# A q pair behind every six convolved blocks: reordering the input projections of a hybrid decoder layer

## The chip, the core and the metric

The kernel runs on one core of a Trainium2 chip. The metric is the device time of one execution in microseconds (us): 998.03 us as the median of three runs (997.76 to 998.39). Five engines work beside each other, each with its own in-order queue, and wait for one another by semaphores: PE (matrix products), DVE (VectorE), ACT (ScalarE), POOL (GpSimd) and SP, which issues the transfers. PE writes its results into eight PSUM banks of 128 x 512 numbers.

## The reference, cut to what matters

One decoder layer on 256 tokens of width 1024, and a final norm. The part that the change touches is the first one, where all input projections are made and two mixers use them:

```python
u = rms_norm(x)
z, xbc, dt, q, k, v, qi, ki, wi, g_ssm, g_att = split(u @ w_in)
# A: a state-space mixer
xbc = silu(causal_dwconv(xbc, conv_w, conv_b))     # 4 taps, 3072 channels: B, C (bc) and xs
xs, B, C = split(xbc)
dt = softplus(dt + dt_bias);  a_cs = cumsum(dt * a)
y  = ((C @ B.T) * exp(a_cs_t - a_cs_s) * causal) @ (xs * dt)      # by chunks of 128 tokens
# B: attention over the 64 keys that an indexer picks
score = sum_h wi_h * relu(qi_h @ ki.T);  keys = top_k(score, 64)
o = softmax(q @ k.T / 8 - slope * dist, over those keys) @ v
# then: merge of both, cross attention, a mixture of 32 experts (top 2), norm
```

## The kernel before, in words

The input projections are made in steps of 128 output columns. A step is 24 matmuls: eight slices of the contraction, three products each, because every fp32 operand is split into a high and a low part (`u_hi`, `u_lo`; `hi_w`, `lo_w`). Weights arrive in units of two steps (1 MB): SP loads `raw_w` into a ring of five (L430), ACT copies out the high part into a ring of three (`split_hi_through`, L606; it has to wait until PE has used the unit three before), and DVE subtracts to get the low part (`split_lo_through`, L925). Each engine works ahead by two units: at the first step of a unit it splits the unit two further on.

The steps run in one list: k, ki, tm (v, wi, dt), four qi, the 24 convolved blocks (bc0 to bc7, xs0 to xs15), eight q, sixteen z, sixteen g, and so on. A table gives each step its PSUM bank: a convolved block takes bank 0 to 3 by its position, every other step bank 0 or 1 by the parity of its number. Before PE starts a step, it waits until the step that used the bank last has been read (`bank_of`): for a convolved block until DVE has finished the convolution (`conv_done`), for the others until ACT has copied the bank out (`evac_act`).

A convolved block goes: PE's step, one tap on ACT into a buffer (L711), three taps on DVE (L1082 twice, L1083), SiLU on ACT (L701). In the kernel before, DVE also does, between these blocks from the thirteenth on, the rounds of the top-k search (`topk_round`: the eight largest of a row half, and their replacement, L1048 and L1049; sixteen rounds in all), the masks on C x B (`cb_out`, L1056 to L1058), and under the q steps the last rounds, the mask of the chosen keys, and the x products (x times dt, L1103), for which PE transposes x (L1636). POOL makes tiles of slope times distance plus mask (`albi_tile`, L540 and L541) for the score of each head, and normalises half of the probabilities (L549).

After q7 PE makes the first scores (L1572), and the z steps begin, with one pair of heads for each two steps: scores, softmax (DVE adds the tile and takes the maximum, ACT takes the exponentials, POOL and ACT normalise), transposes of the probabilities (L1658), values. The g steps follow, with one pair of state-space heads a step: exponents by DVE (L1178 to L1180), exponentials by ACT (`decays`, L782), the product with the masked C x B by POOL (L580), y by PE (L1663). Then come the merge, cross attention, and the experts, whose weights are loaded as slots of memory come free.

The bank table of the kernel before is this one:

```python
bank_no = [(n - CONV_0) % 4 if by_conv[n] else n % 2 for n in range(len(steps))]
```

Of the kernel before, what the change touches and what calls it, by code (L numbers as in the profile page):

```python
# [28 lines left out]
ALU = mybir.AluOpType  # L29
AXX = mybir.AxisListType.X  # L30

P = 128
# [28 lines left out]
def hybrid_block(nc, x, mem, norm_mix, w_in, conv_w, conv_b, dt_bias, a_log, d_skip, ssm_norm,  # L61
# [3 lines left out]
    with ctx:  # L65
# [87 lines left out]
        cacc = flat_work[:, 0:1024].rearrange("p (n w) -> p n w", n=4)  # L153
# [84 lines left out]
        cb_ready, cb_done = sem("cb_ready"), sem("cb_done")  # L238
        acs_ready, acs_hi, acs_done = sem("acs_ready"), sem("acs_hi"), sem("acs_done")
        vwd_turned = sem("vwd_turned")  # L240
        xt_ready, xdt_done = sem("xt_ready"), sem("xdt_done")
# [46 lines left out]
        def loop_place(j, o, off):  # L288
# [7 lines left out]
        steps = (["k", "ki", "tm"] + [f"qi{b}" for b in range(4)] + [f"bc{b}" for b in range(8)]  # L296
                 + [f"xs{b}" for b in range(16)] + [f"q{b}" for b in range(8)] + [f"z{b}" for b in range(16)]
# [8 lines left out]
        CONV_0 = STEP["bc0"]  # L306
        bank_no = [(n - CONV_0) % 4 if by_conv[n] else n % 2 for n in range(len(steps))]

        def wait_evac(eng, name_or_n):

            n = STEP[name_or_n] if isinstance(name_or_n, str) else name_or_n
            if by_dve[n]:
                eng.wait_ge(evac_dve, sum(by_dve[:n + 1]))
            elif by_conv[n]:
                eng.wait_ge(conv_done, n - CONV_0 + 1)
            else:
                eng.wait_ge(evac_act, sum(by_act[:n + 1]))
# [9 lines left out]

        units, LAST_STEP = [("kk", None, KT), ("tm", None, KT)], {"kk": "ki", "tm": "tm"}
        for kind, w, c0, n in (("qi", w_in, C_QI, 2), ("bc", w_in, C_B, 4), ("xs", w_in, C_XS, 8), ("q", w_in, C_Q, 4),
# [3 lines left out]
            for j in range(n):  # L333
# [166 lines left out]
        def _(pool):  # L500
# [50 lines left out]

            pool.wait_ge(consts, 2)
            pool.wait_ge(mask_ready, 1)
            pool.wait_ge(idx_ready, 4)
            albi_tile(0)
            albi_tile(1)
# [31 lines left out]
        def _(act):  # L588
# [107 lines left out]
            xbc = [f"bc{b}" for b in range(8)] + [f"xs{b}" for b in range(16)]  # L696

# [5 lines left out]
            def conv_last_tap(n, name):  # L703

                if name in FIRST_STEP:
                    split_hi_through(UN[FIRST_STEP[name]] + 2)
                act.wait_ge(proj_ready, CONV_0 + n + 1)
# [3 lines left out]
                nc.scalar.activation(cacc[:, n % 4, :], bank[bank_no[CONV_0 + n]][:, 0:SEQ], ACT.Identity,  # L711
                                     scale=cw[:, 3, ch:ch + 1], bias=cbias[:, ch:ch + 1]).then_inc(conv_tap, 1)

            act.wait_ge(prm_ready, 3)
            for n, name in enumerate(xbc):
                conv_last_tap(n, name)
                if n >= 1:
                    conv_out(n - 1)
                if n == 14:
                    act.wait_ge(acs_ready, 1)  # L720
                    nc.scalar.activation(acs_rows[:, :], bank[6][:, 128:384], ACT.Copy).then_inc(acs_hi, 1)

            for b in range(8):
                evac(f"q{b}", qT[:, b, :], scale=HEAD ** -0.5)
                if b == 1:
                    conv_out(23)


            def exps(b):
# [9 lines left out]
                last.then_inc(exp_done, 1)  # L739

# [14 lines left out]
            exps(0)  # L755
# [151 lines left out]
        def _(dve):  # L907
# [79 lines left out]

            dve.wait_ge(prm_tr, 1)
# [63 lines left out]
            def cb_out(g):  # L1052

                dve.wait_ge(cb_ready, g + 1)
                ps = bank[4 + g % 2]
                tt(cbm[:, g, 0:128], ps[:, 0:128], tri[:, :], ALU.mult)  # L1056
                nc.vector.tensor_copy(cbm[:, g, 128:256], ps[:, 128:256])
                tt(cbm[:, g, 256:384], ps[:, 256:384], tri[:, :], ALU.mult).then_inc(cb_done, 1)  # L1058

# [14 lines left out]
            for n in range(24):  # L1074
                if n % 2 == 0:
                    split_lo_through(UN["bc0"] + n // 2 + 2)
                dve.wait_ge(conv_tap, n + 1)
                ps, cbuf = bank[bank_no[CONV_0 + n]], cacc[:, n % 4, :]
                ch = n + 16 if n < 8 else n - 8
                for k in (2, 1):  # L1080
                    late = CONV_K - 1 - k
                    link(stt(cbuf[:, late:SEQ], ps[:, 0:SEQ - late], cw[:, k, ch:ch + 1], cbuf[:, late:SEQ], ALU.mult, ALU.add))  # L1082
                stt(cbuf[:, 3:SEQ], ps[:, 0:SEQ - 3], cw[:, 0, ch:ch + 1], cbuf[:, 3:SEQ], ALU.mult, ALU.add)\  # L1083
                    .then_inc(conv_done, 1)
                if n >= 12:
                    topk_round(n % 2)
                if n == 15:
                    decay_biases()
                if n in (14, 15, 18, 19):
                    cb_out((14, 15, 18, 19).index(n))  # L1090
            for j in range(4):
                split_lo_through(UN["q0"] + j + 2)
                if j < 2:
                    topk_round(0)
                    topk_round(1)
                if j == 1:

                    link(ts_(selm[:, :], isc[:, :], TAKEN, -1.0, ALU.is_equal, ALU.add))
                    stt(selm[:, :], selm[:, :], -NEG, caus[:, :], ALU.mult, ALU.add).then_inc(mask_ready, 1)
                for i in range(NT):  # L1100

                    dve.wait_ge(xt_ready, 2 * j + i + 1)
                    tt(xdt[:, i, 512 * j:512 * j + 512].rearrange("p (h c) -> p h c", c=HEAD),  # L1103
                       bank[2 + i][:, :].rearrange("p (h c) -> p h c", c=HEAD),
                       dt[:, i, 8 * j:8 * j + 8].unsqueeze(2).to_broadcast([P, 8, HEAD]), ALU.mult)\
                        .then_inc(xdt_done, 1)

# [18 lines left out]

            def sums(b):
# [17 lines left out]
            softmax_in(0)  # L1145
# [337 lines left out]
        def _(pe):  # L1483
# [110 lines left out]
            for b in range(8):  # L1594
                if b % 2 == 0:
                    w = use_unit(f"bc{b // 2}")
                fm_step(f"bc{b}", w, P * (b % 2), u_parts)
                if b == 0:
                    indexer(3)
            for b in range(16):  # L1600
                if b % 2 == 0:
                    w = use_unit(f"xs{b // 2}")
                fm_step(f"xs{b}", w, P * (b % 2), u_parts)
                if b == 3:

                    pe.wait_ge(dt_ready, 2)
                    mm(bank[6][:, 0:32], tri[:, :], dA[:, 0, :], start=True, stop=True)
                    mm(bank[6][:, 32:64], tri[:, :], dA[:, 1, :], start=True, stop=True)
                    mm(bank[6][:, 64:96], ones[:, :], dA[:, 0, :], start=True, stop=True)
                    for i in range(NT):  # L1610
                        left = dA_four[:, i, :, :].rearrange("p a h -> p (a h)")
                        last = mm(bank[6][:, P + P * i:2 * P + P * i], left, tri[:, :], start=True, stop=True)
                    last.then_inc(acs_ready, 1)
                if b in (5, 9):

                    pe.wait_ge(conv_silu, 8)
                    pe.wait_ge(idx_relu, 4)
                    for g in ((0, 1) if b == 5 else (2, 3)):
                        if g >= 2:
                            pe.wait_ge(cb_done, g - 1)  # L1620
                        mm(bank[4 + g % 2][:, 0:256], bc[:, g, 0:P], bc[:, 4 + g, :], start=True, stop=True)
                        mm(bank[4 + g % 2][:, 256:384], bc[:, g, P:SEQ], bc[:, 4 + g, P:SEQ], start=True,
                           stop=True).then_inc(cb_ready, 1)
            for b in range(8):
                if b % 2 == 0:
                    w = use_unit(f"q{b // 2}")
                fm_step(f"q{b}", w, P * (b % 2), u_parts)

                i, q = b % 2, b // 2
                pe.wait_ge(conv_silu, 8 + 4 * (q + 1))  # L1630
                if b >= 2:
                    pe.wait_ge(xdt_done, b - 1)
                else:
                    pe.wait_ge(conv_done, 23 + b)
                for c in range(4):
                    last = tp(bank[2 + i][:, P * c:P * c + P], ysT[:, 4 * q + c, P * i:P * i + P], ident[:, :])  # L1636
                last.then_inc(xt_ready, 1)


            def scores(b):  # L1640
                wait_evac(pe, f"q{b}")
                if b == 0:
                    pe.wait_ge(cb_done, N_GROUPS)
                else:
                    pe.wait_ge(sc_used, 2 * b)
                two_heads(qT, k2, b).then_inc(sc_ready, 1)

            def prob_transposes(b):
                for a in range(2):
                    pe.wait_ge((pn_ready, pn_odd)[a], b + 1)  # L1650
                    if b == 0:
                        pe.wait_ge(xdt_done, 8)
# [365 lines left out]
```

## Time and profile before

| | |
|---|---|
| median of three runs | 998.03 us (997.76 to 998.39) |
| the profiled execution, and its span | 998.65 us, 996.9 us |
| PE busy | 913.2 us (92%) |
| DVE busy | 448.2 us (45%) |
| ACT busy | 307.6 us (31%) |
| POOL busy | 107.1 us (11%) |
| read from memory | 276.06 MB, 278 GB/s over the span |

The span goes from the first to the last instruction; the time holds some 2 us more around it. The shares are means over stages that differ: DVE is busy most of the time in the first 170 us and hardly at all later, and the DMA engines the other way round. The wait in brackets at a row's end is the time that its engine stood idle before it, with what released it. Matmuls overlap, so a row's duration is longer than the distance to the next one; PE's pace is read from the starts.

### The profile page before, as it was taken

How to read it: one execution, taken by the hardware profiler on the slowest of the kernel's cores; microseconds unless marked ns; L12 is line 12 of the kernel's file. 1: busy time of each engine (PE TensorE's matmuls, PEld its weight loads, DVE VectorE, ACT ScalarE, POOL GpSimd, SP SyncE). 2: the span in 40 equal slices, each digit the busy share in tenths (PEclk: the TensorE clock that was granted, in tenths of full speed). 3: DMA queues.
4: the chain of work that ended last, by engine and by line, in shares of the span. 5: the costliest groups of instructions: out<-in, count | busy, mean ns of one | idle time of the engine just before them, and what ended most of it. 6: DMA issues, size and time to landing. Idle time of an engine off the chain costs nothing.

```text
span 996.9 us, 13802 instructions
## 1 busy us (share of the span) xinstructions
PE 913.2 (92%) x5695; PEld 631.1 (63%) x5695; DVE 448.2 (45%) x823; ACT 307.6 (31%) x499; POOL 107.1 (11%) x115
## 2 busy tenths in 40 slices
PE   3799899998999999999898999999999998998896
PEld 3799898898778999879675343434343343433432
DVE  5478997776786765364536121212121111210212
ACT  4455445667667443344333000000000000000002
POOL 1000006964662000000000000000000000000000
PEclk8899899999999999999999999999999999999999
DMA  9445354344435667756269999999999999999994
GB/s 214 156 139 180 107 168 146 110 127 128 128 111 159 196 183 282 253 169 213 83 223 413 373 423 420 421 420 422 420 422 420 422 421 422 420 420 422 421 415 162
DMA packets 111896, 278.01 MB, mean 279 GB/s; under 512 B 14866, under 2 KB 78402, under 8 KB 87770
## 3 DMA queue, kind: packets, MB, share of 16 engines
q1 hardware_dynamic: 111690, 276.61, 73.9%
q8 instruction: 45, 0.74, 0.3%
q10 hardware_dynamic: 144, 0.52, 0.1%
q14 instruction: 17, 0.14, 0.0%
HBM read 276.06 MB, written 1.05 MB: 278 GB/s over the span
## 4 chain that ended last, share of the span: by engine, by line
PE 62%; DVE 11%; DMA 10%; issue 5%; ACT 4%; SPq 4%; POOL 3%; DVEq 0%; POOLq 0%; ACTq 0%
PE bank L1895 15%; PE bank L1494 9%; PE bank L1926 9%; PE bank L1496 9%; PE bank L1495 9%; DMA moe<-in_w_e_up_dram 8%; SPq L393 4%; DVE lo_w L925 3%; PE bank L1862 3%; PE bank L1912 2%; POOL work L580 2%; ACT hi_w L606 2%; DMA moe<-in_w_e_down_dram 1%; DVE work L1082 1%; PE bank L1572 1%
## 5 line engine op out<-in xcount | busy, mean ns | idle before, releaser
L1895 PE MATMUL bank<-moe,xg 128*64 128x512 f32 x1008 | 224.9, 595 | 15.8 <-DMA moe<-in_w_e_up_dram 10.2
L1494 PE MATMUL bank<-u_hi,hi_w 128*128 128x256 f32 x632 | 184.7, 292 | 10.5 <-DVE lo_w L925 10.5
L925 DVE TENSOR_TENSOR lo_w<-raw_w,hi_w 128x2048 fp32r<-128x2048 f32 x68 | 155.4, 2290 | 59.0 <-ACT hi_w L606 58.8
L1496 PE MATMUL bank<-u_hi,lo_w 128*128 128x256 f32 x632 | 181.1, 286 | 0.0
L1895 PEld LDWEIGHTS bank<-moe,xg 128*64 128x64 f32 x1008 | 73.6, 137 | 150.1 <-issue 149.4
L1495 PE MATMUL bank<-u_lo,hi_w 128*128 128x256 f32 x568 | 163.1, 287 | 0.0
L606 ACT ACTIVATE hi_w<-raw_w 128x2048 fp32r<-128x2048 f32 x68 | 128.5, 1891 | 31.5 <-PE bank L1496 29.5
L1494 PEld LDWEIGHTS bank<-u_hi,hi_w 128*128 128x128 f32 x632 | 123.8, 196 | 14.6 <-issue 9.6
L1496 PEld LDWEIGHTS bank<-u_hi,lo_w 128*128 128x128 f32 x632 | 123.6, 196 | 0.0
L1926 PE MATMUL bank<-moe,moe_buf 128*64 128x512 f32 x480 | 107.0, 596 | 5.7 <-DVE xg L1419 4.7
L883 ACT ACTIVATE y_pair_hi<-bank 128x512 fp32r<-128x512 f32 x32 | 19.1, 597 | 300.9 <-PE bank L1926 281.6
L1495 PEld LDWEIGHTS bank<-u_lo,hi_w 128*128 128x128 f32 x568 | 111.6, 196 | 0.0
L1926 PEld LDWEIGHTS bank<-moe,moe_buf 128*64 128x64 f32 x480 | 33.9, 137 | 69.9 <-issue 64.0
L1450 DVE TENSOR_TENSOR y_pair_lo<-bank,y_pair_hi 128x512 fp32r<-128x512 f32 x32 | 22.1, 692 | 117.5 <-ACT y_pair_hi L883 117.5
L1439 DVE SCALAR_TENSOR_TENSOR moe_buf<-moe_buf,bank 128x512 f32<-128x512 f32 x16 | 12.0, 748 | 110.3 <-PE bank L1895 110.3
L1427 DVE CAST ST<-bank 128x256 fp32r<-128x256 f32 x16 | 6.8, 425 | 105.9 <-PE bank L1904 105.9
L877 ACT ACTIVATE moe_buf<-bank 128x512 f32<-128x512 f32 x16 | 9.6, 597 | 123.5 <-PE bank L1895 123.5
L1494 PE MATMUL bank<-a_hi,hi_w 128*128 128x256 f32 x128 | 36.7, 287 | 1.4 <-DVE gates L1207 1.4
L1494 PE MATMUL bank<-y_hi,hi_w 128*128 128x256 f32 x128 | 36.3, 284 | 0.0
L1495 PE MATMUL bank<-y_lo,hi_w 128*128 128x256 f32 x128 | 36.2, 283 | 0.0
L1496 PE MATMUL bank<-y_hi,lo_w 128*128 128x256 f32 x128 | 36.2, 283 | 0.0
L1495 PE MATMUL bank<-a_lo,hi_w 128*128 128x256 f32 x128 | 36.2, 283 | 0.0
(314 smaller groups left out, 1367.9 us busy)
## 6 DMA issues: line engine op xcount, KB each, us to landing
moe<-in_w_e_up_dram SPq DMA_DIRECT2D x64, 1024.0 KB, 26.0
moe<-in_w_e_down_dram SPq DMA_DIRECT2D x64, 1024.0 KB, 26.3
moe<-in_w_e_gate_dram SPq DMA_DIRECT2D x62, 1024.0 KB, 26.0
raw_w<-in_w_in_dram SPq DMA_DIRECT2D x34, 1024.0 KB, 5.6
raw_w<-in_w_ssm_out_dram SPq DMA_DIRECT2D x8, 1024.0 KB, 5.9
raw_w<-in_w_xkv_dram SPq DMA_DIRECT2D x8, 1024.0 KB, 5.7
raw_w<-in_w_att_out_dram SPq DMA_DIRECT2D x4, 1024.0 KB, 5.0
raw_w<-in_w_mix_out_dram SPq DMA_DIRECT2D x4, 1024.0 KB, 5.3
```

The lines of the kernel that those rows point to most:

```text
L393: sp.dma_start(moe_slot[s][a][:, :].rearrange("p (t n) -> p t n", t=t if by_columns else t // 2), src)\
L580: nc.gpsimd.tensor_tensor(mdec[:, 2 * ((b + 1) % 2) + a, :], seg[:, 2 * (b % 2) + a, :], cbm[:, h // 8, :], ALU.mult).then_inc(m_ready, 1)
L606: nc.scalar.activation(hi_w[:, m % HI_RING, 0:w], raw_w[:, m % RING, 0:w], ACT.Copy)\
L925: tt(lo_w[:, m % RING, 0:w], raw_w[:, m % RING, 0:w], hi_w[:, m % HI_RING, 0:w].bitcast(F32), ALU.subtract).then_inc(lo_done, 1)
L1450: tt(y_pair_lo[:, c, :], bank[2 + c][:, :], y_pair_hi[:, c, :].bitcast(F32), ALU.subtract).then_inc(m_ylo, 1)
L1494: mm(dst, left[0], right[0], start=first, stop=False)
L1495: mm(dst, left[0], right[1], start=False, stop=False)
L1496: return mm(dst, left[1], right[0], start=False, stop=last)
L1862: last = mm(bank[b0 + q % 2][:, 256 * (k % 2):256 * (k % 2) + 256], part[:, i, k, :], S[:, i, :, :], start=(i == 0 and part is xn_hi), sto ...
L1895: last = mm(ps[64 * a:64 * a + 64, :], xg[:, k, P * o + CAP * a:P * o + CAP * a + CAP], w[:, k % (KT // 2), :], start=(k == 0), stop=(k == ...
L1912: last = mm(acc_bank[i][c][:, :], ST[o][:, i, :], y[:, c, :], start=False, stop=False, skip_group_check=True)
L1926: last = mm(bank[2 + c][64 * a:64 * a + 64, :], hT[:, k, CAP * a:CAP * a + CAP], w[:, k % 2, 512 * c:512 * c + 512], start=(k == 0), stop= ...
```

## The change

The list of steps is reordered: four groups, each of six convolved blocks and then two q steps (bc0 to bc5, q0, q1; bc6, bc7, xs0 to xs3, q2, q3; and so on). The weight units follow the same order. The bank table's rule stays as it is. The search rounds go behind the third to the eighteenth block, the mask behind the nineteenth. ACT copies C x B and the transposed x out of PSUM, and POOL then masks and multiplies in place; two tables say behind which step that is done. The first scores are made behind xs15, their softmax and exponentials under q6 and q7. The buffer of the convolution moves, so that the probabilities of the first scores don't overlap it. On DVE the split of unit qi1 moves ahead of the parameter copies, and in the g steps ACT takes the exponentials of the next step ahead of the squares.

```diff
-        cacc = flat_work[:, 0:1024].rearrange("p (n w) -> p n w", n=4)
+        cacc = flat_work[:, 3584:4608].rearrange("p (n w) -> p n w", n=4)
...
-        steps = (["k", "ki", "tm"] + [f"qi{b}" for b in range(4)] + [f"bc{b}" for b in range(8)]
-                 + [f"xs{b}" for b in range(16)] + [f"q{b}" for b in range(8)] + [f"z{b}" for b in range(16)]
+        convolved = [f"bc{b}" for b in range(8)] + [f"xs{b}" for b in range(16)]
+        conv_and_q = [s for j in range(4) for s in convolved[6 * j:6 * j + 6] + [f"q{2 * j}", f"q{2 * j + 1}"]]
+        steps = (["k", "ki", "tm"] + [f"qi{b}" for b in range(4)] + conv_and_q
+                 + [f"z{b}" for b in range(16)]
...
+        conv_no = {s: n for n, s in enumerate(convolved)}
         bank_no = [(n - CONV_0) % 4 if by_conv[n] else n % 2 for n in range(len(steps))]
+
+        CB_AFTER = {"q3": (0, 1), "xs8": (2, 3)}
+        XT_AFTER = {"xs5": [(0, 0)], "xs7": [(0, 1)], "xs9": [(1, 0)], "q5": [(1, 1)], "xs13": [(2, 0)], "xs15": [(2, 1)],
+                    "q7": [(3, 0), (3, 1)]}
...
@@ gpsimd
+            def cb_masked(g):
+                pool.wait_ge(cb_evac, g + 1)
+                nc.gpsimd.tensor_tensor(cbm[:, g, 0:128], cbm[:, g, 0:128], tri[:, :], ALU.mult)
+                nc.gpsimd.tensor_tensor(cbm[:, g, 256:384], cbm[:, g, 256:384], tri[:, :], ALU.mult).then_inc(cb_done, 1)
+            def x_times_dt(j, i):
+                pool.wait_ge(xt_evac, 2 * j + i + 1)
+                part = xdt[:, i, 512 * j:512 * j + 512].rearrange("p (h c) -> p h c", c=HEAD)
+                nc.gpsimd.tensor_tensor(part, part, dt[:, i, 8 * j:8 * j + 8].unsqueeze(2).to_broadcast([P, 8, HEAD]),
+                                        ALU.mult).then_inc(xdt_done, 1)
...
@@ scalar
+            def cb_out(g):
+                act.wait_ge(cb_ready, g + 1)
+                nc.scalar.activation(cbm[:, g, :], bank[4 + g % 2][:, 0:384], ACT.Copy).then_inc(cb_evac, 1)
+            def xt_out(j, i):
+                act.wait_ge(xt_ready, 2 * j + i + 1)
+                nc.scalar.activation(xdt[:, i, 512 * j:512 * j + 512], xt_bank(j, i)[:, :], ACT.Copy).then_inc(xt_evac, 1)
+            for name in conv_and_q:
+                ready = tapped
+                if name in conv_no:
+                    conv_last_tap(tapped, name)
+                    tapped += 1
+                else:
+                    evac(name, qT[:, int(name[1:]), :], scale=HEAD ** -0.5)
+                if silu_next < ready:
+                    conv_out(silu_next)
+                    silu_next += 1
+                if name == "q6":
+                    exps(0)
...
+            decays(2)
             for b in range(2, 16):
-                decays(b)
                 evac(f"g{b}", gates[:, b, :])
+                if b + 1 < 16:
+                    decays(b + 1)
                 square_y(b - 2)
...
@@ vector
+            split_lo_through(UN["qi1"])
             dve.wait_ge(prm_tr, 1)
             nc.vector.tensor_copy(prm[:, 0:136], bank[4][:, 0:136]).then_inc(prm_ready, 1)
...
+            for name in conv_and_q:
+                if name in FIRST_STEP:
+                    split_lo_through(UN[FIRST_STEP[name]] + 2)
+                if name not in conv_no:
+                    continue
+                n = conv_no[name]
+                dve.wait_ge(conv_tap, n + 1)
...
+                if 2 <= n < 18:
+                    topk_round(n % 2)
...
+                if name == "xs6":
+                    decay_biases()
+                if name == "xs15":
+                    softmax_in(0)
...
@@ tensor
+            for name in conv_and_q:
+                if name in FIRST_STEP:
+                    w, c0 = use_unit(FIRST_STEP[name]), 0
+                fm_step(name, w, c0, u_parts)
+                c0 += P
...
+                if name == "xs15":
+                    scores(0)
+                for g in CB_AFTER.get(name, ()):
+                    c_times_b(g)
+                for j, i in XT_AFTER.get(name, ()):
+                    x_turned(j, i)
```

What PE's queue holds around the first q step, before: the first matmul of each step (23 more follow each) from xs13 to q1, with the transposes of x.

```order
L1494 MATMUL bank1<-u_hi_64,hi_w_51 128x256 [waits conv_done]
...
L1494 MATMUL bank2<-u_hi_64,hi_w_51 128x256 [waits conv_done,lo_done]
...
L1494 MATMUL bank3<-u_hi_64,hi_w_51 128x256 [waits conv_done]
...
L1494 MATMUL bank1<-u_hi_64,hi_w_51 128x256 [waits conv_done,lo_done]
...
L1636 MATMUL bank2<-ident,ysT_56 128x128 [waits conv_done,conv_silu]
...
L1494 MATMUL bank0<-u_hi_64,hi_w_51 128x256 [waits conv_done]
```

And after the change: the first matmul of the steps bc4, bc5, q0, q1 and bc6.

```order
L1526 MATMUL bank0<-u_hi_64,hi_w_51 128x256 [waits conv_done,lo_done]
...
L1526 MATMUL bank1<-u_hi_64,hi_w_51 128x256 [waits conv_done]
...
L1526 MATMUL bank1<-u_hi_64,hi_w_51 128x256 [waits conv_done,lo_done]
...
L1526 MATMUL bank0<-u_hi_64,hi_w_51 128x256 [waits conv_done]
...
L1526 MATMUL bank0<-u_hi_64,hi_w_51 128x256 [waits evac_act,lo_done]
```

Before, three steps stood between two uses of one bank; now the first q of a group follows bc5 in bank 1, and the next block follows the second q in bank 0.

DVE's queue where the parameters are copied, before (L925 is the split of a weight unit, L989 the parameter copy, L996 the copy of v, wi and dt):

```order
L984 TENSOR_TENSOR head_sel<-ident 64x32
L989 COPY prm<-bank 128x136 [waits prm_tr,prm_in]
L990 TENSOR_TENSOR wr<-wr,bank 128x288
L992 COPY prm<-bank 128x16
L996 COPY small_tm<-bank 128x256 [waits vwd_turned]
...
L1022 TENSOR_SCALAR small_tm<-small_tm 128x2x8
L925 TENSOR_TENSOR lo_w<-raw_w,hi_w 128x2048 [waits hi_done,dve_chain]
L925 TENSOR_TENSOR lo_w<-raw_w,hi_w 128x2048 [waits hi_done]
```

And after (L975 is the split, L1040 the parameter copy):

```order
L1034 TENSOR_TENSOR head_sel<-ident 64x32
L975 TENSOR_TENSOR lo_w_50<-raw_w_49,hi_w_51 128x2048 [waits hi_done,prm_in]
L1040 COPY prm<-bank4 128x136 [waits prm_tr]
L1041 TENSOR_TENSOR wr<-wr,bank4 128x288
L1043 COPY prm<-bank5 128x16
L1047 COPY small_tm<-bank2 128x256 [waits vwd_turned]
```

One of the two splits that stood behind the whole chain on dt stands ahead of the copies now.

## Rows read from the trace of the kernel before

**Rows 1.** The page: busy tenths of the DMA engines in 40 slices

```profile
DMA  9445354344435667756269999999999999999994
```

**Rows 2.** Timeline of PE: start us, us, engine, line, operation, [idle before <-releaser]

```profile
38.63 0.93 PE L1572 MATMUL bank<-ki,qiT 64*128 64x128 f32 x8 [0.75 <-ACT qiT L663]
43.80 0.58 PE L1494 MATMUL bank<-u_hi,hi_w 128*128 128x256 f32 x1 [4.24 <-DVE lo_w L925]
...
47.99 0.28 PE L1495 MATMUL bank<-u_lo,hi_w 128*128 128x256 f32 x1
48.11 0.28 PE L1496 MATMUL bank<-u_hi,lo_w 128*128 128x256 f32 x1
...
53.44 0.38 PE L1494 MATMUL bank<-u_hi,hi_w 128*128 128x256 f32 x1
...
113.41 1.22 PE L1621 MATMUL bank<-bc 128*128 128x256 f32 x2 [3.10 <-DVE cbm L1058]
...
163.31 0.93 PE L1572 MATMUL bank<-k,qT 64*128 64x128 f32 x8
...
173.95 0.55 PE L1658 MATMUL bank<-ident,work 128*128 128x128 f32 x3 [1.41 <-ACT work L752]
```

**Rows 3.** Stretches of 4 us: busy PE, PEld, DVE, ACT, POOL; PEclk, DMA, GB/s

```profile
44.00:48.00 4.00, 4.00 (x20) 4.00 (x21) 3.48 (x6) 0.00 (x0) 0.00 (x0) 0.51 0.00 0
116.00:120.00 4.00, 4.00 (x22) 4.00 (x22) 3.77 (x11) 2.22 (x2) 0.00 (x0) 0.55 0.01 4
172.00:176.00 4.00, 2.60 (x22) 2.36 (x21) 3.33 (x5) 3.96 (x10) 3.75 (x4) 1.00 0.84 258
```

**Rows 4.** Timeline of DVE

```profile
61.45 2.29 DVE L925 TENSOR_TENSOR lo_w<-raw_w,hi_w 128x2048 fp32r<-128x2048 f32 x1
...
97.49 2.29 DVE L925 TENSOR_TENSOR lo_w<-raw_w,hi_w 128x2048 fp32r<-128x2048 f32 x1 [0.86 <-ACT hi_w L606]
...
127.96 2.28 DVE L925 TENSOR_TENSOR lo_w<-raw_w,hi_w 128x2048 fp32r<-128x2048 f32 x1
130.16 0.99 DVE L1082 SCALAR_TENSOR_TENSOR work<-bank,prm,work 128x255 f32<-128x255 f32 x2
...
131.58 0.28 DVE L1048 MAX8 st<-isc 128x8 f32<-128x128 f32 x1
...
132.29 1.00 DVE L1082 SCALAR_TENSOR_TENSOR work<-bank,prm,work 128x255 f32<-128x255 f32 x2
...
133.72 0.42 DVE L1048 MAX8 st<-isc 128x8 f32<-128x256 f32 x1
...
134.70 2.29 DVE L925 TENSOR_TENSOR lo_w<-raw_w,hi_w 128x2048 fp32r<-128x2048 f32 x1
...
171.22 2.56 DVE L925 TENSOR_TENSOR lo_w<-raw_w,hi_w 128x2048 fp32r<-128x2048 f32 x1
```

**Rows 5.** Timeline of ACT

```profile
28.07 1.90 ACT L606 ACTIVATE hi_w<-raw_w 128x2048 fp32r<-128x2048 f32 x1
...
95.24 0.42 ACT L701 ACTIVATE ysT<-work 128x256 f32<-128x256 f32 x1 [2.57 <-DVE work L1083]
95.56 1.90 ACT L606 ACTIVATE hi_w<-raw_w 128x2048 fp32r<-128x2048 f32 x1
97.36 0.55 ACT L711 ACTIVATE work<-bank,prm 128x256 f32<-128x256 f32 x1
```

**Rows 6.** Timeline of POOL

```profile
152.83 2.84 POOL L541 TENSOR_TENSOR qiT<-qiT,selm 128x384 f32<-128x384 f32 x1
...
157.02 1.02 POOL L541 TENSOR_TENSOR qiT<-qiT,selm 128x384 f32<-128x384 f32 x1
...
164.92 1.17 POOL L540 TENSOR_SCALAR qiT<-dist 128x384 f32<-128x384 f32 x1 [6.89 <-DVE work L1117]
...
249.34 0.74 POOL L568 TENSOR_TENSOR ysT<-ysT,zs 128x256 f32<-128x256 f32 x1 [2.97 <-DVE ysT L1158]
```

**Rows 7.** Waits of PE over the span: total us, times, longest

```profile
PE bank L1663 <- POOL work L580: 6.8, 8, 1.5
```

More of the change, by code:

```diff
@@ L332, in hybrid_block @@
                                ("vx", w_xkv, D, 2), ("qx", w_xq, 0, 4), ("xo", w_xo, 0, 2)):
-            for j in range(n):
+            for j in range(*n) if isinstance(n, tuple) else range(n):
                 if kind == "ao":
@@ L739, in exps @@
                 last.then_inc(exp_done, 1)
+            tapped, silu_next = 0, 0
+            for name in conv_and_q:
[10 more added lines that the diff above has]
+                    exps(0)
+                if name == "xs4":
+                    act.wait_ge(acs_ready, 1)
+                    nc.scalar.activation(acs_rows[:, :], bank[6][:, 128:384], ACT.Copy).then_inc(acs_hi, 1)
+                for g in CB_AFTER.get(name, ()):
+                    cb_out(g)
+                for j, i in XT_AFTER.get(name, ()):
+                    xt_out(j, i)
             def values_hi(b):
@@ L1073, in _ @@
             dve.wait_ge(prm_ready, 3)
[L1074 to L1106, printed above, removed]
             def softmax_in(b):
@@ L1593, in _, with decay_sums @@
                     indexer(b - 1)
[L1594 to L1614, printed above, removed]
+            def decay_sums():
+                pe.wait_ge(dt_ready, 2)
+                mm(bank[6][:, 0:32], tri[:, :], dA[:, 0, :], start=True, stop=True)
+                mm(bank[6][:, 32:64], tri[:, :], dA[:, 1, :], start=True, stop=True)
+                mm(bank[6][:, 64:96], ones[:, :], dA[:, 0, :], start=True, stop=True)
+                for i in range(NT):
+                    left = dA_four[:, i, :, :].rearrange("p a h -> p (a h)")
+                    last = mm(bank[6][:, P + P * i:2 * P + P * i], left, tri[:, :], start=True, stop=True)
+                last.then_inc(acs_ready, 1)
@@ L1616, in _, with c_times_b @@
+            def c_times_b(g):
+                if g == 0:
                     pe.wait_ge(conv_silu, 8)
                     pe.wait_ge(idx_relu, 4)
[L1618 to L1634, printed above, removed]
+                elif g >= 2:
+                    pe.wait_ge(cb_evac, g - 1)
+                mm(bank[4 + g % 2][:, 0:256], bc[:, g, 0:P], bc[:, 4 + g, :], start=True, stop=True)
@@ L1635, in _, with x_turned @@
+                mm(bank[4 + g % 2][:, 256:384], bc[:, g, P:SEQ], bc[:, 4 + g, P:SEQ], start=True,
+                   stop=True).then_inc(cb_ready, 1)
+            def x_turned(j, i):
+                pe.wait_ge(conv_silu, 8 + 4 * (j + 1))
+                if (j, i) == (3, 1):
+                    pe.wait_ge(acs_done, 3)
+                elif 2 * j + i:
+                    pe.wait_ge(xt_evac, 2 * j + i)
                 for c in range(4):
[L1636 removed]
+                    last = tp(xt_bank(j, i)[:, P * c:P * c + P], ysT[:, 4 * j + c, P * i:P * i + P], ident[:, :])
```

71 lines of the change are left out of this document (38 added, 33 removed).

## The prediction

> **What bounds the kernel now.** I read the page's busy slices first. From the 22nd of the 40 slices to the last but one, the DMA engines are nine tenths busy or more [rows 1]: the second half streams expert weights. Those loads are released by the steps ahead of them, so a microsecond won or lost before that half moves the whole end one for one. The change lies before it.
>
> The timelines of the front half come next. PE works there at a matmul every 0.12 us, 24 to a step, so a step is 2.88 us. Its gaps and its clock are the losses [rows 2, 3]. At 43.80 it has waited 4.24 us for the low half of a weight unit, and then it runs at half clock (granted 0.51, the 1.2 GHz level, against 1.00): 19 matmuls from 43.80 to 47.99 took 4.19 us where 19 x 0.12 = 2.28 would do, 1.9 lost. The wait of 3.10 us at 113.41 was followed by the same half clock (0.55), the one of 1.41 at 173.95 was not (1.00). So a wait of about 3 us costs 1.9 more.
>
> VectorE (DVE) is the engine that PE waits for. In the timeline of DVE the stretch between two weight splits has two blocks of 1.43 (130.16 to 131.58, 132.29 to 133.72), a short search round of 0.71 and a long one of 0.98, and the split 2.2: 6.75 for two blocks, where PE needs 5.76 [rows 4]. Without search rounds it is not free either: the SiLU of a block (95.24) stands on ScalarE (ACT) ahead of the next split's first half (95.56), DVE's second half waits for that (97.49, after 0.86 idle), and then comes the conv: 0.3 + 1.9 + 2.2 + 1.6 = 6.0 for two blocks [rows 4, 5]. PE survives this because four banks let it run up to four blocks ahead; it does not stand still for each block.
>
> **The change part by part, first the gain.** The split of unit qi1 moves ahead of DVE's parameter copies. Its first half ends on ACT at 28.07 + 1.90 = 30.0 [rows 5], so the second is there by 32.3, and PE, done with the first index product at 39.5, no longer waits till 43.80. That saves 4.24 + 1.9 = 6.1, and the blocks start at 47.3 instead of 53.44 [rows 2]. DVE has one split less in its way there and reaches the first of the blocks' splits at about 61.45 - 6.3 = 55.1 [rows 4].
>
> **The loss.** The steps now go six blocks, two q, four times over. Blocks still take banks 0, 1, 2, 3, 0, 1 by position; a q takes bank 1 or 0 by whether its step number is odd. So the first q of each group wants bank 1, which the block right before it has just filled, and PE stands until DVE has convolved that block. What DVE is behind at the sixth block, four banks no longer hide. I follow DVE group by group; each q pair is then 5.76 of PE, plus 1.9 after a wait of 3 us.
>
> Group 1. Split till 57.3; third block 6.0 later by the loop, fifth 6.75 later with the two rounds, sixth after 1.43 + 0.71, done after another 1.6: 73.7. PE could start its q at 47.3 + 6 x 2.88 + 0.85 = 65.4. It waits 8.3, and the pair ends at 73.7 + 1.9 + 5.76 = 81.4.
>
> Group 2, from that end. The next split's first half needs the q unit finished, and the evacuation comes first: 0.5 + 1.9 + 2.2 = 4.6 until the first conv. Then DVE is the chain: six convs 8.6, five rounds 4.1, two splits 4.4, 0.4 for the second block's tap, 0.1 to signal: 22.2. PE: 0.7 until its bank is read (0.75 in such a place, at 38.63 [rows 2]), six steps 17.3, decay sums 0.5: 18.5. It waits 3.7; period 22.2 + 1.9 + 5.76 = 29.9, to 111.3.
>
> Group 3. The C x B products now stand before it; two evacuations hold ACT till 1.9, 1.5 later than before, and decay biases add 1.1, less the 0.4 idle: 24.4. PE needs 21.2 (two pairs of these products 2.6, six steps 17.3, three sets of transposes 1.3). It waits 3.2; period 32.1, to 143.4.
>
> Group 4. No rounds. An x copy ahead of the split on ACT puts the first conv at 5.3; two turns of the loop 12.0 with 0.9 for ACT's further copies, then 1.43 + 1.6: the sixth is done at 21.2. PE is there at 19.6 (six steps, scores, two transposes): a wait of 1.6, no clock loss. Pair and two transposes 6.7: period 27.9, to 171.3. In the trace z0 starts at 163.31 + 0.93 = 164.2 [rows 2], so 7.1 later.
>
> Twelve mask steps and eight x products leave DVE for ACT copies and POOL. That shortens DVE's queue in the third quarter of the stretch and under the q steps, and the sums above already count it as gone. What it frees, DVE spends waiting for taps while the q pairs run.
>
> **First scores under the last q blocks.** They take 0.85 off the end of the stretch (counted above). But the z steps then wait for GpSimd (POOL). In the trace POOL starts its bias tiles at 164.92, DVE's softmax and ACT's exponentials follow them, and PE waits for the last of these rows till 173.95 [rows 2, 6]. Now the last two x products stand in POOL's queue ahead of these tiles. No row has such a product; a product of 128x384 takes 1.02 when undisturbed and 2.84 when it met a DVE split [rows 6], so one of 128x512 is, scaled by its columns, 1.36 to 3.8 (an estimate). I take the lower, as DVE then waits and splits nothing. ACT copies these two out only behind the first exponentials and the last q, so by its queue the first product starts some 1.1 after z0, and the tiles at 1.1 + 2 x 1.36 = 3.8 in place of 0.8: 3.0 later, and PE with them. The range keeps 3.0 to 7.9.
>
> Splits and products meet in other places too. The split at 171.22, begun under a POOL tile, took 2.56 against 2.29 elsewhere: 0.27 lost [rows 4]. Six x products before the last pair could cost 6 x 0.27 = 1.6; most fall into DVE's waits, and I take nothing. The Trainium skill, SBUF — State Buffer (Who interferes with whom), says that a VectorE instruction with two SBUF inputs and a GpSimd instruction that reads SBUF exclude each other: the second one fully blocks. The product of 2.84, begun during a split, agrees with it; the split that lost only 0.27 under a tile of 1.17 does not. By the rule the sum would be up to 8 us more.
>
> **The later stretches.** In the g steps the next exponentials move ahead of two short activations on ACT. PE waits there for POOL's products, 6.8 us in all [rows 7], but POOL had just waited 2.97 for DVE's output (249.34 [rows 6]), which stands behind a split, whose first half on ACT begins no earlier than before. I cost it at nothing, between a loss of 0.5 (one activation) and the gain of all 6.8. Moving the convolution's buffer costs nothing: the same bytes, elsewhere.
>
> **Sum.** 7.1 + 3.0 = 10.1. The profiled run took 998.65 with a span of 996.9, 0.6 above the median of 998.03. On the median: **1008.2 us**.
>
> **Rivals.**
> The clock holds in the two waits of 3.2 to 3.7. For it: they are close to the 3.10 that dropped it, and the fall depends on what went just before. Against it: that row itself. 1008.2 - 3.8 = 1004.4.
>
> The clock falls at the start of the z steps also. The wait there grows from 1.4 to about 4.5, in two parts with scores between them. 1010 to 1012.
>
> DVE keeps up (the other side: faster). If what left its queue let DVE be done with each sixth block as soon as its tap comes, each q would wait only 0.2 + 0.55 + 1.55 = 2.3. The stretch is then 32 x 2.88 + 8.3 (index, sums, C x B, transposes, scores) + 4 x 2.3 + 0.8 = 110.5, from 47.3 to 157.8, 6.4 earlier; with 3.0 lost at z: 994.6. It decides where DVE's six blocks take no more than PE's. Against it: 4.6 + five rounds + two splits stand in DVE's queue in each of the middle groups. The Trainium skill, Perfetto Trace Analysis (Matmuls), asks that independent matmul groups rotate through the banks so that the evacuation of one lies beside the next; this change breaks that four times, and the 2.3 per q is what it would cost by that rule alone.
>
> The early split does not come early (parameters landing late, or its first half): the 6.1 is not won, 1014.3. Against it: ACT has the half by 30.0, and DVE idles then. Splits shut out by POOL: were a split to lose the whole of an x product, six of them make 6 x 1.36 = 8.2, 1016.4; against it stand the 0.27 [rows 4].
>
> Chances: forecast 0.52; clock holds 0.19; clock falls at z 0.13; DVE keeps up 0.07; early split lost or splits shut out 0.06; a mixture that ends near no change 0.03. The likeliest's own range is 1006 to 1010. The range 1001 to 1013 takes in both clock cases and leaves out some 0.15. About 0.2% is what a measurement here tells from no change. Faster 0.07, within 0.03, slower 0.90.
>
> **What would show it.** Right: PE idle four times before a first q, about 8, 4, 3 and 1.6 us, released by the last line of the conv; half clock after the first three; no wait near 43.8 and blocks from 47.3; POOL's tiles starting 4 us after z0 and a PE wait there; all later stretches shifted alike. Wrong: waits of 2 to 3 us each before the q, DVE idle before the sixth conv, or a z start before 164.

## The result and the profile after

The changed kernel took 1011.22 us (median of 4 runs, 1010.05 to 1011.87), the kernel before 998.21 beside it (997.76 to 999.93): a ratio of 1.0126, 95% interval 1.0108 to 1.0143. The forecast was 1008.2, slower, within 1001 to 1013. The profiled span grew from 996.9 to 1009.7 us.

The timeline of PE of the changed kernel answers to [rows 2]. Its lines 1526 to 1528 are 1494 to 1496 of before.

```profile
46.97 0.38 PE L1526 MATMUL bank<-u_hi,hi_w 128*128 128x256 f32 x1
...
73.74 0.56 PE L1526 MATMUL bank<-u_hi,hi_w 128*128 128x256 f32 x1 [8.20 <-DVE work L1148]
...
82.11 0.36 PE L1526 MATMUL bank<-u_hi,hi_w 128*128 128x256 f32 x1 [0.56 <-ACT qT L696]
...
103.98 0.36 PE L1526 MATMUL bank<-u_hi,hi_w 128*128 128x256 f32 x1 [3.26 <-DVE work L1148]
...
136.61 0.55 PE L1526 MATMUL bank<-u_hi,hi_w 128*128 128x256 f32 x1 [3.96 <-DVE work L1148]
...
166.79 0.36 PE L1526 MATMUL bank<-u_hi,hi_w 128*128 128x256 f32 x1 [1.55 <-DVE work L1148]
...
173.41 0.36 PE L1526 MATMUL bank<-u_hi,hi_w 128*128 128x256 f32 x1
...
182.08 0.93 PE L1604 MATMUL bank<-k,qT 64*128 64x128 f32 x8 [1.64 <-DVE work L1126]
...
185.74 0.90 PE L1694 MATMUL bank<-ident,work 128*128 128x128 f32 x3 [2.26 <-ACT work L801]
...
328.67 0.36 PE L1526 MATMUL bank<-a_hi,hi_w 128*128 128x256 f32 x1 [1.42 <-DVE gates L1239]
```

The blocks start at 46.97 where they started at 53.44. Then PE stands four times before the first q of a group, each time released by the last line of a block's convolution (L1148), and the z steps begin at 173.41 instead of 164.2. Two waits in the first z steps take the place of the one of 1.41. The last row is a landmark far behind the change, the wait for the gates, which before has at 314.79:

```profile
314.79 0.36 PE L1494 MATMUL bank<-a_hi,hi_w 128*128 128x256 f32 x1 [1.41 <-DVE gates L1207]
```

So 13.9 us are lost by there. From this row to the end it is 1009.7 - 328.67 = 681.0 against 996.9 - 314.79 = 682.1: nothing more is lost in the second half, and 1.1 is regained. In the ten profiles of the runs below this remainder lies between 681.4 and 683.3, so this row shows, to about 1 us, what an edit in the first half is worth.

The stretches of 4 us (columns as in [rows 3]; PEclk is the third column from the end):

```profile
72.00:76.00 4.00, 2.26 (x10) 2.29 (x11) 3.82 (x8) 1.70 (x1) 0.00 (x0) 0.50 0.00 0
104.00:108.00 4.00, 4.00 (x23) 4.00 (x24) 2.94 (x4) 0.00 (x0) 0.00 (x0) 0.65 0.41 143
140.00:144.00 4.00, 4.00 (x25) 4.00 (x25) 0.00 (x0) 0.69 (x2) 0.00 (x0) 0.66 0.00 0
184.00:188.00 4.00, 2.26 (x11) 2.26 (x12) 3.12 (x5) 3.76 (x10) 3.74 (x4) 0.50 0.34 116
188.00:192.00 4.00, 4.00 (x26) 3.59 (x25) 3.17 (x6) 0.68 (x4) 3.83 (x5) 0.68 0.00 0
```

The granted clock is at half (the 1.2 GHz level) behind the first three of the four waits, and also behind the pair of waits at the z steps. How much each cost can be counted: at half clock matmuls start 0.21 apart instead of 0.12. Over the matmuls that do, the excess is 1.67 us behind 73.74, 1.47 behind 103.98, 2.52 behind 136.61 and 1.68 behind 185.74.

DVE and POOL answer to [rows 4] and [rows 6]. DVE first:

```profile
29.71 2.29 DVE L975 TENSOR_TENSOR lo_w<-raw_w,hi_w 128x2048 fp32r<-128x2048 f32 x1 [6.32 <-ACT hi_w L639]
...
54.97 2.29 DVE L975 TENSOR_TENSOR lo_w<-raw_w,hi_w 128x2048 fp32r<-128x2048 f32 x1
...
119.47 1.00 DVE L1147 SCALAR_TENSOR_TENSOR work<-bank,prm,work 128x255 f32<-128x255 f32 x2
120.51 0.48 DVE L1148 SCALAR_TENSOR_TENSOR work<-bank,prm,work 128x253 f32<-128x253 f32 x1
...
126.64 1.07 DVE L1110 TENSOR_TENSOR pos_all<-pos_all 128x32 f32<-128x32 f32 x1
...
130.60 2.29 DVE L975 TENSOR_TENSOR lo_w<-raw_w,hi_w 128x2048 fp32r<-128x2048 f32 x1
...
154.59 2.71 DVE L975 TENSOR_TENSOR lo_w<-raw_w,hi_w 128x2048 fp32r<-128x2048 f32 x1 [0.38 <-ACT hi_w L639]
...
179.12 0.56 DVE L1126 TENSOR_TENSOR work<-bank,qiT 128x384 f32<-128x384 f32 x1 [5.10 <-POOL qiT L554]
...
181.38 0.56 DVE L1126 TENSOR_TENSOR work<-bank,qiT 128x384 f32<-128x384 f32 x1 [1.70 <-POOL qiT L554]
```

And POOL:

```profile
120.00 1.04 POOL L575 TENSOR_TENSOR xdt<-xdt,prm 128x512 f32<-128x512 f32 x1 [5.43 <-ACT xdt L754]
126.62 1.04 POOL L575 TENSOR_TENSOR xdt<-xdt,prm 128x512 f32<-128x512 f32 x1 [5.58 <-ACT xdt L754]
130.62 2.59 POOL L568 TENSOR_TENSOR cbm<-cbm,tri 128x128 f32<-128x128 f32 x1 [2.95 <-ACT cbm L749]
133.17 0.45 POOL L569 TENSOR_TENSOR cbm<-cbm,tri 128x128 f32<-128x128 f32 x1
...
154.13 1.02 POOL L554 TENSOR_TENSOR qiT<-qiT,selm 128x384 f32<-128x384 f32 x1
...
174.63 2.05 POOL L575 TENSOR_TENSOR xdt<-xdt,prm 128x512 f32<-128x512 f32 x2 [7.36 <-ACT xdt L754]
176.76 1.17 POOL L553 TENSOR_SCALAR qiT<-dist 128x384 f32<-128x384 f32 x1
178.01 1.00 POOL L554 TENSOR_TENSOR qiT<-qiT,selm 128x384 f32<-128x384 f32 x1
```

The two last x products stand at 174.63 ahead of the bias tiles, as forecast, and DVE's softmax waits 5.10 for the first tile. What the forecast had not: an add of 32 columns on DVE, the decay biases, took 1.07 us while an x product that had begun 0.02 earlier ran through it.

### The profile page after: what moved, and what is told of

The parts are those of the page before. It is cut to its first block, busy times and chain, and to the rows that moved or that the text cites. A ratio compares the mean times of both kernels' runs of the same rounds, so it can differ in the third digit from the quotient of the medians.

```text
span 1009.7 us, 13812 instructions
## 1 busy us (share of the span) xinstructions
PE 918.1 (91%) x5695; PEld 635.5 (63%) x5695; DVE 442.0 (44%) x803; ACT 314.2 (31%) x511; POOL 120.9 (12%) x131
## 4 chain that ended last, share of the span: by engine, by line
PE 62%; DVE 11%; DMA 10%; ACT 5%; issue 4%; SPq 4%; POOL 3%; DVEq 0%; POOLq 0%; ACTq 0%
PE bank L1931 15%; PE bank L1526 9%; PE bank L1528 8%; PE bank L1527 8%; PE bank L1962 8%; DMA moe<-in_w_e_up_dram 8%; DVE lo_w L975 3%; SPq L406 3%; PE bank L1898 3%; ACT hi_w L639 2%; PE bank L1948 2%; POOL work L613 2%; DVE work L1147 2%; DMA moe<-in_w_e_down_dram 1%; DVE work L1148 1%
## 5 line engine op out<-in xcount | busy, mean ns | idle before, releaser
L975 DVE TENSOR_TENSOR lo_w<-raw_w,hi_w 128x2048 fp32r<-128x2048 f32 x68 | 155.7, 2294 | 85.5 <-ACT hi_w L639 85.2
```

Of the source, the lines that this page charges most:

```text
L975: tt(lo_w[:, m % RING, 0:w], raw_w[:, m % RING, 0:w], hi_w[:, m % HI_RING, 0:w].bitcast(F32), ALU.subtract).then_inc(lo_done, 1)
```

## The experiments

**The bank.** A q step takes the bank that follows the last block's. The first transposes of the probabilities, which use these banks, wait for the last q as well; nothing else moves:

```diff
-        bank_no = [(n - CONV_0) % 4 if by_conv[n] else n % 2 for n in range(len(steps))]
+        bank_no = [(n - CONV_0) % 4 if steps[n] in conv_and_q else n % 2 for n in range(len(steps))]
...
                         pe.wait_ge(conv_done, len(conv_no))
+                        wait_evac(pe, "q7")
```

> The changed kernel, but a q step takes the bank that follows the last block's (2 and 3) instead of 0 or 1, and the first probability transposes, which use banks 2 and 3, wait for the last two q evacuations as well. Theory (the loss is the bank that the block just before still holds): the four waits of 8.2, 3.3, 4.0 and 1.6 us before the first q of a group go, the half clock behind them with them; VectorE's 24 blocks, 16 rounds and 16 splits of about 1.43, 0.85 and 2.3 us then run through from 55 us and PE through 32 steps of 2.88 us and 8.3 of other products from 47.0: the z steps start at 150 to 156 us instead of about 174, and the kernel takes 987 to 994 us. Rival (VectorE alone sets the pace, and a wait that goes before a q comes back before the next block): only the half clock is won back, 1004 to 1007 us.

It took 988.63 us, 0.9901 of the kernel before (0.9885 to 0.9918). PE's timeline, the last line of the sixth block's convolution on DVE, and PE's waits for it from 25 to 200 us (total, times, longest), here and then in the changed kernel:

```profile
66.53 0.28 PE L1526 MATMUL bank<-u_hi,hi_w 128*128 128x256 f32 x1
...
150.03 0.36 PE L1526 MATMUL bank<-u_hi,hi_w 128*128 128x256 f32 x1
...
158.79 0.93 PE L1604 MATMUL bank<-k,qT 64*128 64x128 f32 x8 [1.73 <-DVE work L1126]
...
304.79 0.36 PE L1526 MATMUL bank<-a_hi,hi_w 128*128 128x256 f32 x1 [1.42 <-DVE gates L1239]
```

```profile
74.26 0.48 DVE L1148 SCALAR_TENSOR_TENSOR work<-bank,prm,work 128x253 f32<-128x253 f32 x1
```

```profile
PE bank L1526 <- DVE work L1148: 0.3, 1, 0.3
```

```profile
PE bank L1526 <- DVE work L1148: 17.0, 4, 8.2
```

Of 17.0 us of waiting for the convolution 0.3 are left, and the z steps begin 23.4 us earlier: 16.7 for the waits, 5.7 for the half clock behind the first three (1.67 + 1.47 + 2.52), 0.6 for the wait at 82.11; the rest was not followed. The rival falls: VectorE does not set the pace of the whole stretch. It is late at each sixth block here too: the first q starts at 66.53, and the convolution of the block before it ends only at 74.74, 8.2 later; at the other three groups it is 6.0, 4.2 and 2.0 behind. But PE goes on with the q pair in the meantime, and over eight steps VectorE catches up. In the changed kernel the bank made PE stand still just while VectorE was catching up.

**The early split, undone and alone.** One line is taken out of the changed kernel, or put into the kernel before:

```diff
             dve.wait_ge(prm_in, 16 * N_PRM)
-            split_lo_through(UN["qi1"])
             dve.wait_ge(prm_tr, 1)
```

> The changed kernel without the early split of unit qi1 (VectorE splits it where the kernel before does). Theory: the wait of about 4.2 us in the fourth index step and the half clock behind it come back, the blocks start near 53.4 us, everything after is 6.1 later: about 1017.3 us. Rival (the 6.1 us are swallowed, since VectorE is behind anyway and the wait before q0 shrinks by as much): 1011 to 1013 us.

> The kernel before with one line more: the split of unit qi1 ahead of VectorE's parameter copies, as in the changed kernel. Theory: blocks start at 47.3 instead of 53.4 us and VectorE's first block split 6.3 earlier; all later stretches keep their lengths: 998.2 - 6.1 = 992.1 us. Rival (PE gets ahead but waits for VectorE later on): 996 to 998 us.

Alone in the kernel before it gives 992.44 us, 0.9942 (0.9925 to 0.9958), as the theory had it; blocks start at 47.18. Without it the changed kernel takes 1018.56 (1014.97 to 1021.4), 1.0208 of before (1.0173 to 1.0243). The four runs lie in two pairs, 1015.0 and 1016.0, 1021.1 and 1021.4; only the one of 1016.0 was profiled, so what made the other pair longer is not shown. In this profile the wait is back, the blocks start at 53.32, 6.35 later (0.23 of it stands already at the first index product, 38.50 against 38.27), but the gates wait ends only 4.1 later:

```profile
43.66 0.58 PE L1525 MATMUL bank<-u_hi,hi_w 128*128 128x256 f32 x1 [4.23 <-DVE lo_w L975]
...
110.83 0.36 PE L1525 MATMUL bank<-u_hi,hi_w 128*128 128x256 f32 x1 [3.26 <-DVE work L1147]
...
332.81 0.36 PE L1525 MATMUL bank<-a_hi,hi_w 128*128 128x256 f32 x1 [1.41 <-DVE gates L1238]
```

```profile
108.00:112.00 4.00, 1.17 (x10) 1.20 (x11) 3.75 (x12) 2.39 (x3) 0.00 (x0) 1.00 0.75 226
112.00:116.00 4.00, 4.00 (x36) 4.00 (x35) 1.87 (x1) 0.69 (x2) 0.00 (x0) 1.00 0.12 41
```

Here the second group's wait, 3.26 us as in the changed kernel, was not followed by half clock (1.00 in both stretches). The waits themselves are the same to 0.02, so the rival that they shrink falls; half clock that happened not to come hides about 2 us of the 6 in this one profile (the last section counts it).

**PE kept busy.** Spare matmuls stand ahead of the first q of three groups, in a bank that nobody reads then:

```diff
+            FILL = {"q0": (7, 66), "q2": (7, 25), "q4": (4, 31)}
             for name in conv_and_q:
...
+                if name in FILL:
+                    b, times = FILL[name]
+                    if b == 4:
+                        pe.wait_ge(cb_evac, 3)
+                    for m in range(times):
+                        mm(bank[b][:, 0:SEQ], w[0][:, 0, 0:P], u_hi[:, 0, :], start=True, stop=True)
                 fm_step(name, w, c0, u_parts)
```

> The changed kernel, with 66, 25 and 31 spare matmuls of 0.12 us (into a bank that nobody reads then) on PE ahead of the first q of the groups 1, 2 and 3, in place of most of its idle time there. The spare products are not used. Theory (each of these waits costs 1.9 us more by the half clock that follows it, and the q pair is on the path): granted clock 1.00 through the three q pairs, each pair 1.9 shorter, 5.7 us less: about 1005.5 us. Rival (the clock falls anyway, or what a pair wins is waited for by the next group, as VectorE sets the pace): 1009 to 1011 us.

> The changed kernel once more, unchanged, beside the next run and on the same chip, so that the two can be compared directly. Both theories: 1.2 to 1.3% above the kernel before, about 1011 us.

> The changed kernel with the 66, 25 and 31 spare matmuls again, their products unused. In its first run the wait for the gates came 6.1 us earlier than in the changed kernel, the medians of two different sets of runs only 3.2 apart. Theory (the half clock is worth about 5 to 6 us and carries through; the rest was scatter between sets): 5 to 6 us below the changed kernel run beside it. Rival (the second half gives half of it back): 2.5 to 3.5 us below.

The first run took 1007.99 us, 1.0099 of before (1.0083 to 1.0116). That lay between theory and rival, so both kernels ran again side by side: the changed one 1011.79, 1.0143 (1.0122 to 1.0164), the one kept busy 1006.75, 1.0078 (1.0064 to 1.0092): 5.0 us apart. The windows of this second run kept busy:

```profile
72.00:76.00 4.00, 3.80 (x32) 3.60 (x31) 3.82 (x8) 1.73 (x1) 0.00 (x0) 1.00 0.00 0
104.00:108.00 4.00, 4.00 (x35) 4.00 (x34) 1.16 (x1) 0.69 (x2) 0.00 (x0) 1.00 0.00 0
132.00:136.00 4.00, 3.85 (x32) 3.65 (x32) 3.86 (x7) 1.63 (x1) 0.95 (x1) 1.00 0.41 145
136.00:140.00 4.00, 3.87 (x33) 3.66 (x33) 0.22 (x1) 1.49 (x4) 0.00 (x0) 1.00 0.00 0
180.00:184.00 4.00, 4.00 (x22) 4.00 (x21) 2.46 (x8) 1.55 (x1) 3.83 (x5) 0.52 0.00 0
```

The clock is full through the three q pairs (the third begins at 133.09 here) and half only at z, where nothing was filled in. The excess counted in the changed kernel, 1.67 + 1.47 + 2.52 = 5.7, is nearly what was won at the gates (322.60 and 322.24 against 328.67 and 328.29: 6.1 each time). The first kept-busy run was only 3.2 below the changed kernel by the medians of two sets of runs; side by side it is 5.0. The waits as such stay; it is their aftermath that costs this.

**The last two x products.** GpSimd does them behind its seventh normalise pair:

```diff
                 for j, i in XT_AFTER.get(name, ()):
-                    x_times_dt(j, i)
+                    if name != "q7":
+                        x_times_dt(j, i)
...
                 normalise(2 * b)
+                if b == 6:
+                    x_times_dt(3, 0)
+                    x_times_dt(3, 1)
```

> The changed kernel, but GpSimd does the last two x products behind the seventh of its eight normalise pairs, in a gap of 5.9 us that it has there, instead of ahead of the bias tiles of the second softmax. Theory (those two products of 1.04 us, started at 174.6 us, hold the tiles, the softmax behind them and PE): the tiles are done before 172 us, the softmax waits for PE's scores alone, PE's two waits of 1.64 and 2.26 us in the first z steps shrink to 0.2 to 1.4 together, the half clock behind them goes (1.9): 4.5 to 5.6 us earlier at the g steps, 1005.6 to 1006.7 us. Rival (ScalarE's table load, weight split and exponentials hold PE there as they did in the kernel before; GpSimd only moves the wait): PE still waits about 4 us in two parts, 1010 to 1011 us.

1005.66 us, 1.0076 of before (1.0058 to 1.0094). One PE wait is left at the z steps, and the clock holds there; the products, which met a DVE split, took 4.10 instead of 2.05, but PE's waits for POOL in the g steps stay at 6.6 us in all:

```profile
181.16 0.55 PE L1698 MATMUL bank<-ident,work 128*128 128x128 f32 x3 [0.48 <-ACT work L805]
...
321.97 0.36 PE L1530 MATMUL bank<-a_hi,hi_w 128*128 128x256 f32 x1 [1.42 <-DVE gates L1243]
```

```profile
226.10 4.10 POOL L575 TENSOR_TENSOR xdt<-xdt,prm 128x512 f32<-128x512 f32 x2
```

From z0 (172.31 here) to the gates it is 149.7 us, 155.3 in the changed kernel and 150.6 before. So the products cost 5.6: 3.4 of waits, 1.7 of counted half clock, and 0.5 for which the profile shows no single wait. Of this, 0.4 is half clock that the count leaves out: from the three transposes behind the second wait to the second matmul after them it is 0.92 us in the changed kernel (185.74 to 186.66) and 0.50 here (181.16 to 181.66). At the gates the whole gain is 6.7 (321.97 against 328.67): 1.1 of it had come before z0, where less half clock stood behind the third wait (1.10 against 2.52).

**One x product off the decay biases.** The second of the x products comes behind the masks:

```diff
+                if name == "xs9":
+                    x_times_dt(0, 1)
                 for j, i in XT_AFTER.get(name, ()):
-                    x_times_dt(j, i)
+                    if name != "xs7":
+                        x_times_dt(j, i)
```

> The changed kernel, but GpSimd's second x product (begun at 126.62 us, just as VectorE reads the decay sums) comes later, behind the masks. Theory (VectorE's add of 32 columns took 1.07 us instead of 0.19 because GpSimd's product of 1.04 us ran through it): the add takes 0.2 again, the wait before the third group's first q shrinks from 3.96 to about 3.1 us, and all that follows comes 0.9 earlier. Rival (the add waited for its operand, or VectorE loses the time elsewhere): the add or its neighbour keeps 1 us, and the wait stays at 3.9 to 4.0.

The one run took 1010.24 us. DVE and PE:

```profile
126.47 0.19 DVE L1113 TENSOR_TENSOR pos_all<-pos_all 128x32 f32<-128x32 f32 x1
```

```profile
103.81 0.36 PE L1529 MATMUL bank<-u_hi,hi_w 128*128 128x256 f32 x1 [3.25 <-DVE work L1151]
...
135.55 0.44 PE L1529 MATMUL bank<-u_hi,hi_w 128*128 128x256 f32 x1 [3.09 <-DVE work L1151]
```

The add takes 0.19, the wait 3.09 instead of 3.96, and the third group, from q to q, 31.74 instead of 32.63. The product was what held the add. The gates come 2.8 earlier (325.83), but 1.8 of that is half clock that was shorter here (last section); only the 0.9 belongs to the product.

**The decays in the old order.**

```diff
-            decays(2)
             for b in range(2, 16):
+                decays(b)
                 evac(f"g{b}", gates[:, b, :])
-                if b + 1 < 16:
-                    decays(b + 1)
```

> The changed kernel with ScalarE's decays in the g steps in the order that the kernel before has. Theory (the order is worth nothing, as VectorE's softmax and split chain holds GpSimd): from the first g wait (254.64 us) to the wait for the gates (328.67 us) 74.0 us as before, PE's waits on GpSimd's products 6.8 us in all, within 0.3. Rival (the new order hides an activation per step): up to 1 us more in that stretch, against a loss of the same size if it is worse.

One run, 1011.09 us. PE's waits from 236 to 335 us, here and then in the changed kernel (the row of before is [rows 7]):

```profile
PE bank L1697 <- POOL work L613: 6.7, 7, 1.5
```

```profile
PE bank L1699 <- POOL work L613: 6.6, 7, 1.5
```

From the first of these waits to the gates 327.30 - 253.24 = 74.06 us, against 328.67 - 254.64 = 74.03. The order is worth nothing that one profile of each can show.

**Both repairs together.**

> The rotated banks for q and the two late x products together. Theory: both terms add, as they lie at different places: 988.6 - 4.5 to 5.6 = 983.0 to 984.1 us. Rival (with PE ahead of VectorE in the q steps, what is late at the first z steps is the mask, the search or ScalarE, not the x products): 987 to 989 us, with PE waits of 2 us left in the first two z steps.

983.32 us, 0.9848 of before (0.9832 to 0.9865), the fastest of all: with the bank and the place in POOL's queue mended, the change is a gain of 1.5%. Of the waits at z one is left, and the gates come 16.4 us earlier than before:

```profile
157.50 0.55 PE L1699 MATMUL bank<-ident,work 128*128 128x128 f32 x3 [0.48 <-ACT work L805]
...
298.34 0.36 PE L1530 MATMUL bank<-a_hi,hi_w 128*128 128x256 f32 x1 [1.42 <-DVE gates L1243]
```

## Why the prediction came out as it did

Up to the z steps the mechanism was the forecast one; there a rival came true on top of it. By the medians the forecast was 3.0 us too low (and 0.1 of that is a slip: 998.03 + 10.1 is 1008.1). At the gates it was 3.8 (13.9 against 10.1), of which the second half gave back 1.1.

**The early split** came as worked out: at 29.71 (forecast 30.0), blocks from 46.97 (47.3), DVE's first block split at 54.97 (55.1). Two runs show its worth; the 6.1 are right in the kernel before.

**The four waits.** Forecast 8.3, 3.7, 3.2 and 1.6 at 73.7, 103.6, 135.7 and 164.6; measured 8.20, 3.26, 3.96 and 1.55 at 73.74, 103.98, 136.61 and 166.79. Following VectorE's queue group by group gave each within 0.8. The run with rotated banks shows that the bank was the cause. To rotate through the banks is also what the Trainium skill, Perfetto Trace Analysis (Matmuls), asks for; here breaking the rotation cost 22.6 us by the medians (1011.22 - 988.63), far more than the 2.3 per q that I priced for the rule alone, since VectorE's lag is in it and the clock.

**z0** came 2.1 later than forecast (173.41 against 171.3). The third group lost 0.9 to the add of the decay biases, where "I take nothing" was the step that failed; less half clock behind the first two waits (1.67 and 1.47 for 1.9 each, 0.7 in all) goes against it. The fourth lost 0.6 because the half clock behind the wait of 3.96 cost 2.52, not 1.9, and 0.4 because a split ran into a POOL tile (154.59, 2.71 instead of 2.29). The wait of 0.56 at 82.11, for the evacuation of a q, was not in the sum. Together this is 1.8 of the 2.1; the rest is in smaller differences that were not followed.

I had set the rule of the Trainium skill, SBUF — State Buffer (Who interferes with whom), aside because one split lost only 0.27 under a tile. Here most rows agree with the rule. The add lost 0.88 of the product's 1.04, and a mask on POOL that began 0.02 behind a split (130.60) took 2.59 for 0.47. The split at 154.59 lost 0.42 of the 0.56 that the tile of 154.13 had left. That the split of before lost so little under its tile, a multiplication by a scalar, is left unexplained; one at 183.02 here does the same (2.55, begun 0.10 behind such a tile). Either engine can be the one that waits; in these rows it is the one that came second. The price of 8 us did not come, but the reason that I gave, that most of the six x products fall into VectorE's waits, was wrong. In the trace four of the six (at 120.00, 126.62, 135.33 and 166.23) ran beside a busy VectorE. Only the one at 126.62 met an instruction with both inputs in SBUF, the on-chip memory in which the tiles lie: the add. Beside the other three stood almost only lines that read one input from a PSUM bank, and they kept their usual times, as at 119.47 and 120.51 (1.00 for two, 0.48).

**The z steps.** Forecast 3.0 for the wait, measured 155.3 - 150.6 = 4.7. The queue was right: the first product 1.2 after z0 (forecast 1.1), the tiles 3.35 after it (3.8). An x product took 1.04, not 1.36: scaling the 1.02 of 384 columns by columns was wrong. PE's waits grew by 1.64 + 2.26 - 1.41 = 2.5. But the clock fell behind them, 1.7 more: the second rival, to which I gave 0.13. Of the last 0.5 of the 4.7, 0.4 is half clock outside the count, on the transposes there (0.92 against 0.51 before, 173.95 to 174.46). That the result still lies in the range is no luck, since the range was drawn to take in this case; but in the 1008.2 itself this term was set at nothing, and a wait priced 0.5 too high hid part of the miss. I had read from the wait of 1.41 that the clock holds there. Two waits of 1.64 and 2.26 with 1.4 us of work between them are a different case, and the trace of before had none like it.

**The decays, the early scores, the moved buffer** were costed at nothing or at their 0.85. For the first a run shows it; the other two were not taken apart.

**The rivals.** That the clock falls at the start of the z steps came true: 1011.22 lies in its 1010 to 1012, and above the 1006 to 1010 of the case that I called likeliest. That the clock holds in the waits of about 3 us came true only in the run without the early split, at one wait. That VectorE is done with each sixth block in time was wrong, also with the banks rotated (8.2, 6.0, 4.2 and 2.0 behind); but there PE doesn't wait for it, and the 994.6 of this rival was even passed.

## What to carry to other kernels

Where steps of another kind are put between steps that hand over through rotating buffers, let them take the next buffer of the rotation: a buffer chosen by parity met the newest one each time, and that alone turned a gain of 1% into a loss of 1.3%. Before moving work to an idle engine, look at what stands behind it in that engine's queue when it is not idle: two products of a microsecond, put ahead of the tiles for which everyone waited, cost 5.6. And price the half clock behind a wait of PE of some 3 us, or behind two shorter ones close together, as a chance rather than a number: it cost nothing to 2.5 us here.

## What the hardware showed besides

The same wait did not always cost the same clock. The excess behind each wait, counted as above, in us, by profile:

```
                       8.2 us   3.3 us   4.0 us   z (1.6 and 2.3)
changed                 1.67     1.47     2.52     1.68
changed, again          1.57     1.41     2.43     1.67
late qi1 split          2.14     0        1.96     1.40
old order of decays     1.87     1.47     1.12     0.93
x products late         1.76     1.40     1.10     (one wait of 0.5: 0)
x off the biases        1.59     1.48     1.41     1.02
q banks rotated          -        -        -       1.12
```

(In the row before the last the third wait was 3.09.) One wait of 3.26 us left the clock at full, five of 3.25 or 3.26 halved it; behind the waits of 3.95 to 3.97 the excess ran from 1.10 to 2.52. So two profiles of almost the same kernel can differ by 2 us for this alone: in all it is 7.3 in the changed kernel and 5.4 with the old order of the decays. Why the length differs these runs do not settle.
